# Weight pieces outside, halves of the tokens inside: the loop order within a unit of weight products

### What does this kernel compute?

```python
def hybrid_layer(x, ...):                       # x: (1, 256, 1024), DEPTH = 2 layers
    h = rms_norm(x, norm_g)
    proj = jnp.einsum('bsd,de->bse', h, w_in)   # 1024 x (latents, z, dn, dil, gates)
    (q_lat, kv_lat, z_a, dn_qkv, dn_a, dn_b, z_b, dil_qkv, z_c, gate_logits) = split_last(proj, IN_SPLITS)
    y_a = mla_branch(q_lat, kv_lat, ...)        # two more weight products, attention
    y_b = gated_deltanet_branch(dn_qkv, dn_a, dn_b, ...)
    y_c = dilated_branch(dil_qkv, ...)          # 3 groups of q, k, v; rms_norm of q and k per head
    ys = jnp.stack([y_a * jax.nn.silu(z_a), y_b * jax.nn.silu(z_b), y_c * jax.nn.silu(z_c)], axis=2)
    branch_out = jnp.einsum('bsnc,ncd->bsnd', ys, w_branch)
    mixed = jnp.sum(jax.nn.sigmoid(gate_logits...) * branch_out, axis=2)
    return x + jnp.einsum('bsd,de->bse', mixed, w_out)
```

### What was edited?

The step of TensorE is now `("unit", u, p)` for piece `p`; it does the products of both halves `t` for that piece. The list ORDER and the code of the other engines stay as they were, so the small steps placed inside a unit now stand between its pieces. The first bank of a unit gets its last product 6 matmuls before the unit's end, where it was 12 (units of two full pieces); the second piece is waited for half way through the unit, where it was after a quarter, and the first piece is given back half way, where it was after three quarters.

```diff
             def unit(step, layer):
-                _, u, t = step
+                _, u, p = step
...
-                if t == 0 and what in ("qb", "kvb"):
+                q = piece_at(layer, u, p)
+                k0, k1 = piece(nk, p)
+                hi, lo = view(w_hi, q % SPLIT, k1 - k0, n), view(w_lo, q % SPLIT, k1 - k0, n)
+
+                if p == 0 and what in ("qb", "kvb"):
...
-                if starts:
-                    pe.wait_ge(*free(step, layer))
-                tok = slice(t, S, NT) if by_parity(u) else slice(t * P, (t + 1) * P)
-                b = unit_bank(u, t)
-                o = ps[b][:, 0:n]
-
-                def by_feature(hi, lo, a, k, first, last):
+                if pair:
+                    pe.wait_ge(*taken((pair, (at_k + k0) // 2), layer))
+                pe.wait_ge(lo_done, q + 1)
+
+                def by_feature(b, t, a, k, first, last):
...
-                for p in range(PIECES):
-                    q = piece_at(layer, u, p)
-                    k0, k1 = piece(nk, p)
-                    hi, lo = view(w_hi, q % SPLIT, k1 - k0, n), view(w_lo, q % SPLIT, k1 - k0, n)
-                    if t == 0:
-                        if pair:
-                            pe.wait_ge(*taken((pair, (at_k + k0) // 2), layer))
-                        pe.wait_ge(lo_done, q + 1)
+                for t in range(NT):
+                    if starts and p == 0:
+                        pe.wait_ge(*free(("unit", u, t), layer))
+                    tok = slice(t, S, NT) if by_parity(u) else slice(t * P, (t + 1) * P)
+                    b = unit_bank(u, t)
+                    o = ps[b][:, 0:n]
                     for k in range(k1 - k0):
                         a = at_k + k0 + k
+                        first, final = starts and p == k == 0, ends(u, p) and k == k1 - k0 - 1
                         if what == "dn":
-                            last = by_feature(hi, lo, a, k, starts and p == k == 0, ends(u, p) and k == k1 - k0 - 1)
+                            last = by_feature(b, t, a, k, first, final)
                             continue
-                        mm(o, src[0][:, a, tok], hi[:, k, :], start=starts and p == k == 0, stop=False)
+                        mm(o, src[0][:, a, tok], hi[:, k, :], start=first, stop=False)
                         mm(o, src[0][:, a, tok], lo[:, k, :], start=False, stop=False)
-                        last = mm(o, src[1][:, a, tok], hi[:, k, :], start=False, stop=ends(u, p) and k == k1 - k0 - 1)
+                        last = mm(o, src[1][:, a, tok], hi[:, k, :], start=False, stop=final)
                     if ends(u, p):
                         last.then_inc(bank_full[b], 1)
-                    elif t == NT - 1:
-                        last.then_inc(piece_done, 1)
+                if not ends(u, p):
+                    last.then_inc(piece_done, 1)
```

More of the change, by code:

```diff
@@ L758, in unit @@
                 src, at_k = (yT, 3 if what == "kvb" else 0) if whole(u) else (hT, hf * nk)
-                if t == 0 and what in ("qb", "kvb"):
+                q = piece_at(layer, u, p)
+                k0, k1 = piece(nk, p)
+                hi, lo = view(w_hi, q % SPLIT, k1 - k0, n), view(w_lo, q % SPLIT, k1 - k0, n)
+                if p == 0 and what in ("qb", "kvb"):
                     for j in (0, 1) if what == "qb" else (2,):
                         pe.wait_ge(*taken(("latT", j), layer))
-                if t == 0 and what == "branch":
+                if p == 0 and what == "branch":
                     for j in range(2):
```

### Where does the old version spend its time?

How to read it: one execution, slowest core, us unless ns; L and a number is a source line. 1 busy time by engine, 2 the same in 40 slices (tenths; PEclk the granted TensorE clock), 3 DMA queues, 4 the chain that set the end, 5 groups by cost and what they waited for, 6 DMA issues and landing times.

```text
span 769.7 us, 11699 instructions
## 1 busy us (share of the span) xinstructions
PE 755.1 (98%) x4270; PEld 652.9 (85%) x4270; DVE 584.0 (76%) x844; ACT 475.6 (62%) x1067; POOL 179.1 (23%) x183
## 2 busy tenths in 40 slices
PE   7999999999999999999999999999999999999998
PEld 6999888788887888888899998878888878888886
DVE  6677868988889776776655797789887987667763
ACT  6869585668595654455457768656777856435441
POOL 1165104304231002411032721313050300035100
PEclk9999999999999999999999999999999999999999
DMA  8657636354545445655565564563356545546651
GB/s 244 230 162 219 191 111 188 100 156 138 158 147 180 139 141 169 182 167 192 134 201 179 162 189 136 150 201 115 111 166 163 165 138 164 164 137 191 192 164 55
DMA packets 73039, 124.90 MB, mean 162 GB/s; under 512 B 9757, under 2 KB 17047, under 8 KB 72983
## 3 DMA queue, kind: packets, MB, share of 16 engines
q1 hardware_dynamic: 72560, 124.10, 52.8%
q10 hardware_dynamic: 423, 0.06, 0.0%
HBM read 122.03 MB, written 1.05 MB: 160 GB/s over the span
## 4 chain that ended last, share of the span: by engine, by line
PE 85%; DVE 9%; ACT 3%; issue 2%; DMA 0%; ACTq 0%; DVEq 0%
PE bank L797 22%; PE bank L799 21%; PE bank L798 21%; PE bank L781 3%; PE bank L780 3%; PE bank L779 3%; DVE w_lo L1446 3%; PE bank L937 1%; PE bank L827 1%; PE bank L884 1%; ACT w_hi L1119 1%; PE bank L914 1%; ACT at L1186 1%; PE bank L905 1%; PE bank L932 1%
## 5 line engine op out<-in xcount | busy, mean ns | idle before, releaser
L1446 DVE TENSOR_TENSOR w_lo<-raw,w_hi 128x1024 fp32r<-128x1024 f32 (+4 forms) x240 | 294.8, 1254 | 100.0 <-ACT w_hi L1119 98.5
L1119 ACT ACTIVATE w_hi<-raw 128x1024 fp32r<-128x1024 f32 (+4 forms) x239 | 237.7, 1018 | 76.0 <-PE bank L799 63.8
L797 PE MATMUL bank<-w_hi,hT 128*128 128x512 f32 (+2 forms) x704 | 277.2, 394 | 1.2 <-DVE hT L1497 0.7
L799 PE MATMUL bank<-w_hi,hT 128*128 128x512 f32 (+2 forms) x704 | 270.9, 385 | 0.0
L798 PE MATMUL bank<-w_lo,hT 128*128 128x512 f32 (+2 forms) x704 | 270.5, 384 | 0.0
L797 PEld LDWEIGHTS bank<-w_hi,hT 128*128 128x128 f32 x704 | 132.9, 189 | 26.7 <-DVE hT L1497 1.8
L799 PEld LDWEIGHTS bank<-w_hi,hT 128*128 128x128 f32 x704 | 132.7, 189 | 25.7
L798 PEld LDWEIGHTS bank<-w_lo,hT 128*128 128x128 f32 x704 | 133.0, 189 | 23.2
L1920 POOL TENSOR_TENSOR sm<-sm,tab 128x8 f32<-128x8 f32 (+3 forms) x46 | 53.1, 1155 | 198.0 <-ACT dn L1326 73.2
L1938 POOL TENSOR_TENSOR mixed<-mixed,gate 128x512 f32<-128x512 f32 x12 | 21.1, 1762 | 175.9 <-DVE gate L1467 175.9
L779 PE MATMUL bank<-hT,w_hi 128*128 128x256 f32 x192 | 54.6, 285 | 0.0
(11 more groups left out here) (235 smaller groups left out, 991.1 us busy)
## 6 DMA issues: line engine op xcount, KB each, us to landing
raw<-in_w_in SPq DMA_DIRECT2D x168, 512.0 KB, 3.8
raw<-in_w_branch SPq DMA_DIRECT2D x24, 512.0 KB, 4.1
raw<-in_w_out SPq DMA_DIRECT2D x16, 512.0 KB, 4.2
raw<-in_w_in SPq DMA_DIRECT2D x8, 384.0 KB, 4.8
raw<-in_w_in SPq DMA_DIRECT2D x8, 320.0 KB, 4.1
raw<-in_mla_w_kv_b SPq DMA_DIRECT2D x8, 256.0 KB, 2.8
raw<-in_mla_w_q_b SPq DMA_DIRECT2D x4, 384.0 KB, 3.4
xs<-in_x SPq DMA_DIRECT2D x2, 512.0 KB, 4.8
```

Source lines behind the costliest of these rows:

```text
L797: mm(o, src[0][:, a, tok], hi[:, k, :], start=starts and p == k == 0, stop=False)
L799: last = mm(o, src[1][:, a, tok], hi[:, k, :], start=False, stop=ends(u, p) and k == k1 - k0 - 1)
L1119: av(view(w_hi, q % SPLIT, k1 - k0, n), view(raw, q % RAW, k1 - k0, n), ACT.Copy).then_inc(hi_done, 1)
L1446: tt(view(w_lo, q % SPLIT, k1 - k0, n), view(raw, q % RAW, k1 - k0, n), view(w_hi, q % SPLIT, k1 - k0, n).bitcast(F32), ALU.subtract).then ...
```

### How fast was the old version?

| | |
|---|---|
| time, median of 3 runs | 772.14 us (771.51 to 772.38) |
| the profiled execution's own time | 771.47 us |
| its span | 769.7 us |
| TensorE busy | 755.1 us (98% of the span), granted clock 1.00 throughout |
| TensorE busy from 0 to 6 us, 6 to 12 us | 2.75 us, 4.29 us |
| TensorE busy from 760 to 770 us | 6.52 us |
| VectorE, ScalarE, GpSimd busy | 584.0, 475.6, 179.1 us |
| L1186 and L1189 (evictions), mean of one | 364 ns (of 128 columns), 656 ns |

### What happened to the run time?

Change in run time: +1.1%.

The changed kernel takes 780.23 us (779.99 to 780.44, 4 runs) where the kernel before takes 771.89 us: the ratio is 1.0108 (1.009 to 1.0125), 8.3 us slower. The forecast was 774.8 us, in a range of 771.8 to 778.0.

The account below looks back on a forecast made before the run. TensorE was taken to bound the kernel, busy 755.1 of 769.7 us. 772.1 + 3.0 (dil) + 1.0 (other handovers) - 0.5 (hT) = 775.6, set to 774.8 us for absorption by small steps; range 771.8 to 778.0.

Parts of the forecast that it names:

- Nothing can be won back from the weights: Weight pieces: ScalarE's 63.8 us wait for free slots shortens, but TensorE shows no wait for weights to win back.
- waits for hT: TensorE's 0.7 us of waiting for hT: parts of it are won, say 0.5 us.
- Dil 6 to dil 7: A dil unit following in the same banks behind only four transposes: evictions of 2.2 us cost 1.5 us, twice, 3.0 us.
- The other handovers 1 us together: Remaining bank handovers (dil to dil behind more steps, z to gate): 0.2 us lost at each, 1 us together.
- Small steps may absorb some of it: Small steps may absorb some of the loss, so the sum of 775.6 us is lowered to 774.8 us.

### Why was the prediction right in kind and too small?

Slower by 2.7 us was forecast, slower by 8.3 us was measured (780.23 against 771.89 us).

- **Main cause.** TensorE is busy for 98% of the time, and with the halves of the tokens as the inner loop a unit's first bank is full 1.4 us before the unit's end instead of 2.8, and the next user of the second bank wants it 1.4 us after its start instead of 2.8. Where the eviction in between is long, TensorE now waits: 8.0 to 8.1 us net in each of two profiles. With the old order put back in the eight units around these places, and the new one kept in the other 52 of each layer, the kernel took 771.48 us, ratio 0.9991 (0.9981 to 1.0): the whole loss lies in these units and what they set off.
- **"Nothing can be won back from the weights": right.** The wait of ScalarE for free weight slots fell from 63.8 to 52.8 us and no shorter wait of TensorE for weights came of it. From waits for hT, the activations, 0.5 us was forecast; the output units won 1.0 us. At the start the old order has a wait too, the seventh product 0.66 us behind the sixth (0.35 us of it for hT), and the new order has none; but in four of five profiles of kernels with the new order there, products at the slower pace took this back, and the start-up came out between 0.6 us faster and 1.1 us slower than before.
- **Dil 6 to dil 7 (units 32 and 33, one in the other's banks), forecast 1.5 us a layer: right.** It was 0.90 us before the unit and 0.67 inside it, 3.1 us in both layers. With dil 6 moved to other banks and the order unchanged, both went to 0.00; 0.43 us a layer came back at the next place where TensorE waits for ScalarE.
- **"The other handovers 1 us together": the step that failed.** They came to 5.7 us. The sum counted only a unit that follows a unit in the same banks, at 0.2 us each. Small steps use the banks too: behind dil 1, transposes go into bank 1, and they wait for its eviction, which ScalarE starts only when it is through with bank 0. The two evictions of 2.2 us ran back to back from 521.61 to 525.96 us; before, the first began 1.4 us earlier against TensorE and was over when the second bank filled. That is 0.81 us a layer. In kvb the second bank is wanted after three products instead of six, and ScalarE is still copying a transpose out of it: 0.69 us a layer. From z to gate the first bank goes through two engines of 0.69 us each, with 1.4 us to do it in: 0.57 us a layer, put at 0.2. VectorE's piece for the gate unit behind the dil units was late, 0.56 us a layer; this went with the dil units' order and stayed when dil 6 had other banks (0.5 us), so it hangs on the order and not on that bank, and the chain in between was not followed. Only dil 7 to dil 8, 0.22 us, was as put.
- **"Small steps may absorb some of it", 0.8 us: not seen.** The forecast went from 775.6 to 774.8 us by it. Each place kept its loss to the end of the kernel; what came back is the 1.0 us of the output units, and 0.4 us behind the slow stretch.
- **The clock was not in the sum at all.** In one profiled execution the longer wait, 1.91 us where it was 1.10, was followed by a stretch at a granted clock of 0.50, the 1.2 GHz level; it cost 1.1 us net, in an execution whose start-up was 0.6 us faster than before. In a second execution this did not happen, but the start-up was 0.65 us slower than before. So clock and start-up together are 0.5 to 0.65 us of the 8.6 between the profiles, and the waits are the rest.
- **Which half of the change costs.** With the new order only in units that end a product, the kernel took 776.78 us, 5.2 us above before: the first bank filled late is the larger part, the second one wanted early the smaller.

The Trainium skill (Perfetto Trace Analysis, Matmuls) says that independent groups of matmuls should rotate through different PSUM banks, so that the eviction of one overlaps the next one's matmuls. The trace agrees as far as units go: unit 29, in other banks than dil 4 ahead of it, starts at its old distance of 2.35 us, and dil 7 waited 1.57 us more for the banks of dil 6 and not at all for other ones. But unit 10 is in other banks than the unit ahead of it as well and still lost 0.69 us, to a transpose between the two.

Left open: what holds units 33 and 40 up by 0.13 to 0.20 us with the eight units in the old order, what sets the pace of the first products, and whether the slow stretch in the runs that were not profiled was at the start or behind dil 1.

### What carries over to other kernels?

With two accumulators filled in turn, the loop order sets when each one changes hands. Finishing one after the other gives each eviction half of the unit's time; filling both in turns lets them finish together, and a long eviction can then stand in the way twice, once per bank, when one engine does both. Before such a change, list every user of each bank, small transposes too, with the time from the last product to the next use, and compare it with the eviction's time, not the unit's. Take the new order only where the handovers have room.

### What did the runs show of the hardware?

- TensorE's clock fell after a wait of 1.91 us at 142 us in one execution (granted clock 0.57 from 143 to 147 us; matmuls of 512 columns 0.43 us apart instead of 0.23) and not after the same wait in another execution, nor in layer 1, nor in the profile with the new order only in the ending units, nor in four runs of the kernel with other banks. Two of thirteen runs of the kernel before had a mean clock of 0.998 as well, at 772.7 and 772.8 us against 771.4 us for the fastest; but one at 1.00 took 772.8 us too, so this mean alone does not tell a run's time. The Trainium skill (TensorE: Matmul & The Clock Gate, What's actually happening) says that the number of matmuls at the lower clock at the start varies from run to run; the traces agree, with most of unit 0's first ten products 0.27 us apart in one execution and 0.15 us in another of the same kernel.
- In the execution with 0.27 us between its first products, the profile's granted clock for that stretch reads 1.00, while in the kernel with unit 22 in the old order the same 0.27 us stand beside a reading of 0.55:

```profile
10.00:11.00 1.00, 1.00 (x6) 1.00 0.83 152
```

  So the spacing of the matmuls is the surer sign at the start of a kernel.
